# Bank evacuations ahead of the sums within a tick, and attention accumulators copied to SBUF before the norm

**Profiler page.** How to read it: one execution, slowest core, us unless ns; L and a number is a source line. 1 busy time by engine, 2 the same in 40 slices (tenths; PEclk the granted TensorE clock), 3 DMA queues, 4 the chain that set the end, 5 groups by cost and what they waited for, 6 DMA issues and landing times. The chain is left out here.

```text
span 1691.8 us, 33487 instructions; the slowest of 8 cores (1677.5 to 1691.8 us)
## 1 busy us (share of the span) xinstructions
PE 1447.8 (86%) x10549; PEld 797.6 (47%) x10549; DVE 953.1 (56%) x1821; ACT 938.8 (55%) x1609; POOL 334.7 (20%) x365
## 2 busy tenths in 40 slices
PE   5676778887898878888778796999999999998998
PEld 2333445454454545544445353544455555553443
DVE  3746663545434444445442474448888888883344
ACT  0243655666665666656677374356876666662111
POOL 1111211211212112111130100000054444440000
PEclk9878998999998999989977798999999999999999
DMA  8151211351314312122120665112333333322322
GB/s 135 26 94 26 38 34 32 57 85 30 51 27 79 66 29 48 30 47 52 26 51 2 162 155 120 26 26 84 142 57 57 57 57 57 57 45 81 113 104 108
DMA packets 29814, 108.79 MB, mean 64 GB/s; under 512 B 3432, under 2 KB 3944, under 8 KB 24400
## 3 DMA queue, kind: packets, MB, share of 16 engines
q0 software_dynamic: 19696, 69.72, 24.9%
q1 hardware_dynamic: 9952, 36.95, 6.1%
HBM read 159.60 MB, written 16.78 MB: 104 GB/s over the span
## 5 line engine op out<-in xcount | busy, mean ns | idle before, releaser
L804 ACT ACTIVATE sb_PT<-ps,sb_Bk 128x512 bf16<-128x512 f32 (+3 forms) x640 | 379.2, 661 | 271.0 <-PE ps L545 194.9
L1517 PE MATMUL ps<-at_XT,at_WU 128*128 128x413 bf16 (+1 forms) x1760 | 309.1, 338 | 0.9 <-DVE at_TA L1771 0.9
L1517 PEld LDWEIGHTS ps<-at_XT,at_WU 128*128 128x128 bf16 x1760 | 171.5, 98 | 137.4 <-issue 1.3
L572 PE MATMUL ps<-sb_V,sb_PT 128*128 128x65 bf16 x2368 | 145.2, 200 | 47.4 <-ACT sb_PT L804 32.4
L616 PE MATMUL ps<-sb_WA,at_xb 128*128 128x256 bf16 x1024 | 146.2, 305 | 29.7 <-DVE sb_A L1192 9.5
L1771 DVE SCALAR_TENSOR_TENSOR at_TG<-ps,sb_pp,at_TG 128x411 f32<-128x411 f32 (+1 forms) x220 | 140.9, 640 | 51.4 <-ACT at_TG L1655 51.4
L1418 POOL TENSOR_TENSOR at_H<-at_TG,at_TA 128x411 bf16<-128x411 f32 (+1 forms) x110 | 116.5, 1059 | 252.6 <-ACT at_TG L1663 252.5
L572 PEld LDWEIGHTS ps<-sb_V,sb_PT 128*128 128x128 bf16 x2368 | 112.5, 101 | 100.4 <-issue 82.1
L1449 PE MATMUL ps<-at_WD,at_H 128*128 128x512 bf16 x704 | 153.5, 381 | 4.7 <-POOL at_H L1418 4.7
L1771 DVE SCALAR_TENSOR_TENSOR at_TA<-ps,sb_pp,at_TA 128x411 f32<-128x411 f32 (+1 forms) x220 | 139.8, 636 | 5.3 <-ACT at_TA L1655 5.3
L616 PEld LDWEIGHTS ps<-sb_WA,at_xb 128*128 128x128 bf16 x1024 | 106.5, 108 | 67.0 <-issue 44.9
(11 more groups left out here) (226 smaller groups left out, 2154.1 us busy)
## 6 DMA issues: line engine op xcount, KB each, us to landing
at_xb<-xP POOLq DMA_DIRECT2D x32, 1024.0 KB, 9.5
at_WU<-wslab POOLq DMA_DIRECT2D x68, 256.0 KB, 4.8
at_xin<-xn SPq DMA_DIRECT2D x16, 512.0 KB, 3.8
x2s<-at_X SPq DMA_DIRECT2D x16, 512.0 KB, 2.7
at_xo_in<-x2s SPq DMA_DIRECT2D x16, 512.0 KB, 4.0
out<-at_xo SPq DMA_DIRECT2D x16, 512.0 KB, 2.9
at_WD<-w_down POOLq DMA_DIRECT2D x22, 256.0 KB, 4.2
sb_WB<-winB POOLq DMA_DIRECT2D x4, 1024.0 KB, 15.0
```

The source lines that it names most:

```text
L572: mm = e.matmul(ps[4 + x][:, 65 * q:65 * q + 65], PT[(2 * t + x) % NPT][:, 128 * q - off:128 * q - off + 128], V1[p % 2][:, kt, x, :], sta ...
L804: e.activation(out=PT[no % NPT][:, 0:512 - off], in_=ps[sring.of.get((t, x), 0)][:, 0:512 - off], func=AF.Exp, scale=0.125, bias=Bk[j][:, ...
L1517: mm = e.matmul(ps[k][:, 0:w], WU[n % 4][:, c, :], XT[:, c, 411 * j:411 * j + w], start=(c == 0), stop=(c == NCH - 1))
```

**Starting point.**

| | us |
|---|---|
| median of the runs | 1695.16 |
| fastest run | 1693.89 |
| the profiled execution's own time | 1693.92 |
| its span (slowest core) | 1691.8 |
| spans of the eight cores | 1677.5 to 1691.8 |
| TensorE matmul busy | 1447.8 (86%) |
| VectorE busy | 953.1 (56%) |
| ScalarE busy | 938.8 (55%) |
| GpSimd busy | 334.7 (20%) |

**Computes.**

```python
def _hybrid_mixer(x, w_in, b_fox_f, lb, norm_g, w_out):
    proj = jnp.einsum('bsd,dc->bsc', x, w_in)
    ...
    fox_o = _forgetting_attention(_heads(fq, FOX_HEADS, FOX_HEAD_DIM),
                                  _heads(fk, FOX_HEADS, FOX_HEAD_DIM),
                                  _heads(fv, FOX_HEADS, FOX_HEAD_DIM), fox_logf)
    ...
    o = _hgrn2_chunkwise(...)
    o = o * lax.rsqrt(jnp.mean(jnp.square(o), axis=-1, keepdims=True) + RMS_EPS)
    o = o * norm_g.astype(jnp.float32).reshape(1, HGRN_HEADS, 1, HGRN_VDIM)
    hgrn_o = (_merge(o) * jax.nn.silu(hg.astype(jnp.float32))).astype(dt)
    mixed = jnp.concatenate([fox_o, hgrn_o], axis=-1)
    return jnp.einsum('bsc,cd->bsd', mixed, w_out)
```

**Modification.** Within a tick the phases of every engine are sorted anew. Before: sums in the order of the plan with evacuations among them, then fills, then the odd halves of two fills. After: evacuations (`_d`) first, then the evacuation of the recurrence's states (`st_d`), then the sums, then fills and odd halves as before. TensorE's order stays, as it has only fills and odd halves. At a block's end VectorE now copies the two accumulators to SBUF (`Os`) at the head of the tick, and the next block's first values wait for these copies; the norm is a phase of its own among the sums of the same tick, reads `Os`, and does its three steps for both heads side by side. A signal `copied` is added to the list of signals (that hunk is left out here).

```diff
--- before.py
+++ after.py
@@ -191,6 +191,7 @@
                 PT = [M("PT%d" % i, [128, 512], BF16) for i in range(NPT)]
                 On = [M("On%d" % i, [128, 4, 128], BF16) for i in range(2)]
                 rc = [M("rc%d" % i, [128, 4], F32) for i in range(2)]
+                Os = [M("Os%d" % i, [128, 260], F32) for i in range(2)]
                 rch = M("rch", [8, 2], F32)
                 F2 = [M("F2_%d" % i, [96, 512], BF16) for i in range(4)]
                 ck = M("ck", [128, 32, 8], F32)
...
@@ -392,6 +393,7 @@
                     t = put(t + 1, "gain", n)
                     put(t + 1, "mixed", n)
 
+                    do(FIRST[n] + n_steps(n), "norm", n)
                     t = fill(FIRST[n] + n_steps(n) + 2, 1, "ot", n)
                     do(t + 1, "ot_d", n)
                 for n in range(1, 16):
@@ -417,8 +419,16 @@
                 do(t, "fin")
                 FILLS = ("gate", "turn", "k", "vi", "q", "f", "hp", "qr", "g", "T", "sc", "st", "o", "ss", "ot", "hs", "hv", "ht", "ho")
 
+
+                def turn(ph):
+                    if ph[0] in ("st_o", "hs_o"):
+                        return 4
+                    if ph[0] in FILLS:
+                        return 3
+                    return 1 if ph[0] == "st_d" else 0 if ph[0].endswith("_d") else 2
+
                 for t in plan:
-                    plan[t] = sorted(plan[t], key=lambda ph: 2 if ph[0] in ("st_o", "hs_o") else 1 if ph[0] in FILLS else 0)
+                    plan[t] = sorted(plan[t], key=turn)
                 TICKS = range(min(plan), max(plan) + 1)
 
                 def bank(*phase):
@@ -561,7 +571,7 @@
                         e.wait_ge(*init.past(1))
                     if s == 0 and n:
 
-                        e.wait_ge(*normed.past(n - 1, 1))
+                        e.wait_ge(*copied.past(n - 1, 1))
                     if s >= 8 * j:
                         e.wait_ge(*proj.past("vi", n, (s - 8 * j) // 4, s % 4 // 2))
                     for x in range(2):
@@ -1171,15 +1181,26 @@
                         e.tensor_tensor(out=o, in0=o, in1=wq[j][:, :, 2 * p + x].unsqueeze(2).broadcast_to([128, 4, 65]),
                                         op=ALU.mult).then_inc(*scaled(n, x))
 
+                def dve_copy_out(e, n):
+
+                    for x in range(2):
+                        e.wait_ge(*pv.past(FIRST[n] + n_steps(n) - 1, x))
+                        if n:
+                            e.wait_ge(*normed.past(n - 1, x))
+                        e.tensor_copy(out=Os[x][:], in_=ps[4 + x][:, 0:260]).then_inc(*copied(n, x))
+
                 def dve_norm(e, n):
                     for x in range(2):
-                        e.wait_ge(*pv.past(FIRST[n] + n_steps(n) - 1, x))
-                        o = ps[4 + x][:, 0:260].rearrange("p (t n) -> p t n", n=65)
+                        e.wait_ge(*copied.past(n, x))
+                        o = Os[x][:].rearrange("p (t n) -> p t n", n=65)
                         if n:
                             e.wait_ge(*normed.past(n - 1, x))
                         e.tensor_scalar(out=rc[x][:], in0=o[:, :, 64], scalar1=1e-30, scalar2=None, op0=ALU.max).then_inc(*rcp("max", n, x))
+                    for x in range(2):
                         e.wait_ge(*rcp.past("max", n, x))
                         e.reciprocal(out=rc[x][:], in_=rc[x][:]).then_inc(*rcp(n, x))
+                    for x in range(2):
+                        o = Os[x][:].rearrange("p (t n) -> p t n", n=65)
                         e.wait_ge(*rcp.past(n, x))
                         if n >= 2:
                             e.wait_ge(*ot_ps.past(n - 2))
@@ -1253,14 +1274,14 @@
                               "vi_d": dve_value, "q_d": dve_query, "f_d": dve_forget, "qr_d": dve_query_r, "g_d": dve_out_gate,
                               "hp_d": dve_halo_projections, "sum": dve_sum, "tails": dve_tails, "mids": dve_mids, "ktl": dve_ktl,
                               "qt": dve_qt, "qe": dve_qe, "sc_d": dve_chunk_scores, "st_d": dve_states, "ho_d": dve_halo_out,
-                              "o_d": dve_out, "comb": dve_combine, "gain": dve_gain, "ot_d": dve_out_turned, "hs_d": dve_halo_scores,
+                              "o_d": dve_out, "comb": dve_combine, "gain": dve_gain, "ot_d": dve_out_turned, "norm": dve_norm, "hs_d": dve_halo_scores,
                               "hv_d": dve_halo_norm, "ht_d": dve_halo_turned, "fin": dve_final}
                     for t in TICKS:
                         if 0 < t <= len(STEPS):
 
                             n, s = STEPS[t - 1]
                             if s == n_steps(n) - 1:
-                                dve_norm(e, n)
+                                dve_copy_out(e, n)
                             if s == 8 * (n % 4) + 3:
                                 dve_scale(e, n)
                         go(e, phases, t)
```

More of the change, by code:

```diff
@@ L234, in mix @@
                              "tail_e kdec mids e_neg e_mid e_cum q_ps q_sb qtd ktld g_ps g_sb lgd kt_ps kdT_sb sc_ps scd st_ps "
-                             "state state_b hsd ho_ps o_ps o_sb o_sq ss_ps ssl comb eu gained mixed hfin hfin_a hp_ps hp_sb")
+                             "state state_b hsd ho_ps o_ps o_sb o_sq ss_ps ssl comb eu gained mixed hfin hfin_a hp_ps hp_sb copied")
                 (lbexp, misc, init, gate_ps, gate_exp, gate_log, cums, split, t_ps, ckd, bkd, wqd, proj_ps, proj, s_ps, p_exp, pv, scaled,
@@ L238, in mix @@
                  tail_e, kdec, mids, e_neg, e_mid, e_cum, q_ps, q_sb, qtd, ktld, g_ps, g_sb, lgd, kt_ps, kdT_sb, sc_ps, scd, st_ps, state,
-                 state_b, hsd, ho_ps, o_ps, o_sb, o_sq, ss_ps, ssl, comb, eu, gained, mixed, hfin, hfin_a, hp_ps, hp_sb) = sg
+                 state_b, hsd, ho_ps, o_ps, o_sb, o_sq, ss_ps, ssl, comb, eu, gained, mixed, hfin, hfin_a, hp_ps, hp_sb, copied) = sg
                 sp_s = signals("pp_in hmask_in", "sp")
```

**Effect.** New time over old: 0.9933, so faster.

The change makes the kernel slightly faster: the ratio to the time of before is 0.9933, 95% interval 0.9913 to 0.9953, which on 1695 us is 1684 us, 11 us less. The runs that were not disturbed took 1681.06 and 1685.67 us; the profiled execution is the second, with cores from 1672.3 to 1684.1 us. I had forecast 1670, a gain of 25.

What follows compares the result with a forecast made beforehand. The prediction took TensorE's own order of work to bound the mixers. Evacuations first save 50 us and the norm 6; of these 56, 31 come back, so 25 net: 1695 - 25 = 1670 us, range 1648 to 1694.

Steps and rivals of the forecast that it cites:

- the likeliest class (within 2%): Whole kernel: time within 2% of the time before, given a chance of 0.66.
- the range: Whole kernel: predicted time between 1648 and 1694 us.
- the mechanism of the return: Mixers: part of the saving returns as TensorE meets ScalarE's exponentials and late sums reach ScalarE later; 31 us.
- The norm's own term: Block ends: holding the accumulators for two copies instead of two serial chains saves about half of 12.6 us, say 6.
- The term of 50 us: Mixers: evacuations put first avoid half of TensorE's 100 us of waits for VectorE that are not the norm's.
- 31 us of 56: Mixers: the part of the expected saving put back for waits for exponentials and for sums reaching ScalarE later.
- the case against: Mixers: late sums double ScalarE's 13.2 + 8.6 us and TensorE's 32.4 us, evacuations gain nothing: 1749 us, held unlikely.

**Why the prediction was wrong in its size.**

**What was right.** The direction, the likeliest class (within 2%), the range, and the mechanism of the return: waits for VectorE became waits for ScalarE's exponentials, 18.4 us against 12.8. The norm's own term was near: the next block's first values waited 12.6 us for the norm and wait 7.8 for the copies, 4.8 less where I had said 6.

**The main cause of the 11 us.** They do not come from the sums of the plan. At each block's end VectorE did the six steps of the attention's norm at the head of a tick, some 2 us, and in six blocks an evacuation of the same tick stood behind them: the mixer output's in blocks 6, 10 and 14, the halo output's in 4, 8 and 12. The next projection needs that bank. With the change only two copies of 0.4 us stand ahead. The projection's wait went from 2.7 to 1.4 us in the first three blocks and from 2.0 to 0.8 in the others, and the six blocks became 15 us shorter together. With the copies kept and nothing but the norm put back ahead of the evacuations, the kernel took 15 us more than with the change (ratio to before 1.0022), all of it in these six blocks, though the accumulators were released just as early. About 7.4 us of the 15 are the waits themselves (six times 1.23 us), and the rest is TensorE's clock. At one such place the projection took 3.26 us at a granted 0.57 of the full clock behind a wait of 2.67 us, and 1.89 us at 1.00 behind 1.44 us. Before, it ran below the full clock at 33 of the 48 such places of the eight cores, with the change at none.

**The step that failed.** I counted 100 us of waits as waits for evacuations that stand behind sums, and half of them, 50 us, as avoidable by the new order. I had not read the plan for this. Of the 312 evacuations by VectorE 29 stood behind a sum of their tick, and only three of these after the first four blocks, since the plan lists most evacuations first already. The new order changes 26 ticks of VectorE and no order at all on TensorE, ScalarE or GpSimd. Alone it took 5.8 us off TensorE's waits for VectorE, gave 7.1 to the waits for exponentials, and made the kernel no faster (1.0013). And the waits were not of the kind I took them for: in the trace of before, on core 3, a sum was running on VectorE during 17 of the 94 us that TensorE waited for VectorE in the mixers; with VectorE's sums cut to 16 columns, 66 of the 82 us of TensorE's waits for VectorE other than the norm's were still there. The term of 50 us measured 13.6 with the whole change (18.4 less the norm's 4.8), and 7.4 of these are the six waits behind the norm, which no sum of the plan had caused.

**What I had overlooked.** The norm is itself work that stood ahead of evacuations, at the ends of the blocks named. I priced the change to it only by the wait for the accumulators, not by the evacuations behind it, and these were the larger part. I also counted waits alone and put TensorE's busy time at nothing. It fell by 5.9 of the 9.4 us by which the stretch of the mixers got shorter, with the granted clock at 0.904 instead of 0.897.

**What came back.** I had put 31 us of 56 back for late sums and waits for exponentials, and named, without a price of its own, that a sum then delays the next tick's evacuation. The measured return in waits for exponentials is 12.8 us, of which 5.3 are in block 2. (ScalarE's own waits in that sum, 13.2 and 8.6 us, stand as 14.8 and 9.2 in its list up to 1080 us; the price of the case against would rise by 2 us.)

The dearest return is of the other kind. At the end of block 2 the halo output's evacuation came to stand behind two splittings of the gates' sums, of the two ticks before and now last in their ticks. TensorE's wait for it went from 1.25 to 4.36 us on all cores, the projection behind it took 3.57 us instead of 1.91, and the block lost 5.1 us. With the splitting moved behind the other sums as well, this wait stayed at 4.36 us; the kernel came to 0.9904 of before because ScalarE no longer stood for the combination some steps earlier, where it had stood 3.44 us already in the kernel before. In blocks 7 and 11 the new order put the evacuation of the halo scores ahead of that of the states, and TensorE waits 1.4 us for the states there, where it waited 0 to 0.5; with the copies and the old order these blocks take 84.4 and 84.8 us, with the change 87.1 and 86.2.

At the start of blocks 5, 9 and 13 the norm's two products, which now come behind the gain that sets GpSimd going, took 2.50 us instead of 0.76 beside a GpSimd operation, and the scan and the key evacuation behind them came late. That this cost time is not shown: with the norm back ahead of the gain the products took their 0.42 us each, and the blocks were no shorter (46.5, 47.1 and 47.7 us, beside 46.2, 47.0 and 47.7). What block 15 lost, 1.0 us, stays open.

**The parts are not additive.** The copies with the old order give 0.9963, the order alone 1.0013, both 0.9933: in blocks 4, 8 and 12 the halo output's evacuation passes the norm only if the norm is a phase of the plan and the order puts evacuations first. There the wait is 0.80 us with both, 2.22 with the copies alone and 2.03 before.

**What to carry to other kernels.**

Before counting a wait as "evacuation behind other work", list for each tick what really stands ahead of the evacuation, in the engine's order, work outside the plan included, and measure how long that work runs during the wait; the wait's total alone says nothing of it. Where a chain of small steps reads a PSUM bank, copy the bank out in one step, let the other evacuations pass, and do the chain behind them; the copy pays by what it lets pass, more than by the earlier release. What is moved back in one engine's queue shows up as a wait of the next engine, or in front of the next tick's evacuation, so list that tick too. And look at what TensorE's clock does behind a wait before pricing it: here about half of the gain was clock. No run tried the copies with the old order and the halo output's evacuation alone moved ahead of the norm; as an estimate from the block lengths it would keep the gains of the six blocks without the losses of blocks 2, 7 and 11, and without the 3 us that the order gained in block 1.

**What the runs showed of the hardware.**

The projections that wait for VectorE at the start of the six even blocks from 4 to 14 give 48 places on eight cores. With the change, waits of 0.8 and 1.4 us left TensorE's granted clock at 1.00 at all of them. Before, waits of 2.0 to 2.7 us were followed by a lower clock at 33 of the 48, and the projection then took 2.5 to 3.5 us instead of 1.89. The length of the wait alone does not decide it: behind the same 2.02 us ahead of block 8 it ran at 1.00 on some cores and at 0.55 on others. So a wait of over 2 us cost here up to another 1.6 us, and shortening it paid twice.

Work of VectorE that touches only SBUF was held up by GpSimd. At the start of block 5, with the change, on core 5, the norm's two products and GpSimd's operations beside them, and the projection that waits for the key evacuation (`KT`) behind them:

```profile
351.69 1.19 POOL L492 TENSOR_SCALAR sb_R<-sb_R,sb_lbt 128x1024 f32<-128x1024 f32 x1 [1.34 <-DVE sb_osb L1170]
352.87 1.42 POOL L513 TENSOR_TENSOR sb_A<-sb_osb,sb_gf 128x512 bf16<-128x512 f32 x1
```

```profile
352.07 2.50 DVE L1207 TENSOR_TENSOR sb_On<-sb_Os,sb_rc 128x256 bf16<-128x256 f32 x2
354.50 2.28 DVE L1070 TENSOR_TENSOR_SCAN sb_R<-sb_rmask,sb_R 128x1024 f32<-128x1024 bf16 x1
356.69 0.66 DVE L1012 CAST sb_KT<-ps 128x512 bf16<-128x512 f32 x1
...
357.50 0.71 PE L626 MATMUL ps<-sb_WA,at_xb 128*128 128x256 bf16 x5 [1.64 <-DVE sb_KT L1012]
```

The two products took 2.50 us, three times the 0.76 of other blocks, and ended with GpSimd's work, at 354.57 and 354.29 us. All eight cores show it at the start of blocks 5, 9 and 13. Before, from PSUM and ahead of the gain that sets GpSimd going, the products took 0.42 us each at all 16 block ends. With the norm at the head of the tick they read SBUF as well but stand ahead of the gain again, and all 32 took 0.42 us. So it is the later place that brought them beside GpSimd; whether a product that reads PSUM would have been held there is not shown. The same was seen of a cast between SBUF tiles in the splitting, with another of its casts held in each order (2.48 us before, 2.42 with the change, each 0.42 otherwise). With the splitting last, on core 3, it took 2.58 us instead of 0.41 when it began 0.17 us after a GpSimd product of 2.46 us, and ended 0.29 us after that:

```profile
185.23 2.58 DVE L933 CAST at_F<-at_cs 96x512 bf16<-96x512 f32 x1
```

```profile
185.06 2.46 POOL L500 TENSOR_TENSOR sb_kd<-sb_R 128x1024 bf16<-128x1024 f32 x1 [3.62 <-ACT sb_R L859]
```

The Trainium skill, "SBUF — State Buffer", section "🔬 SBUF: two separate sides", says that VectorE (in a mode with two ports, or with two inputs in SBUF beside a GpSimd operation that reads SBUF) and GpSimd share one pair of ports, which the one that starts first holds for its whole instruction while the other is blocked. The trace agrees: what began behind a GpSimd instruction ended within 0.3 us of its end.
